# Fourth expert tile: more of its dots placed behind the projections, fewer under the attention

### Which function is being tuned?

```python
x = layer_norm_affine(DEEPNORM_ALPHA * x + g1[:, None] * mix, p['ln1_g'], p['ln1_b'])
ffn = peer_ffn(modulate(x, sh2, sc2), p['peer_w_q'], p['peer_subkeys'], p['peer_u'], p['peer_v'])
...
def expert_block(args):
    xt, e, g = args
    act = jax.nn.gelu(jnp.einsum('td,tkd->tk', xt, jnp.take(u_tab, e, axis=0)), approximate=False) * g
    return jnp.einsum('tk,tkd->td', act, jnp.take(v_tab, e, axis=0))
```

### Which lines change?

When the dots of tile 3 are dealt out, a projection counts twice its cost; items of `CHAIN` count nothing, as before. The stretch, its end and all other placements are the same. Only this tile is dealt with `pace`.

```diff
 def pace(x):
 
-    return 0 if x[0] in CHAIN else cost(x)
+    return 0 if x[0] in CHAIN else 2 * cost(x) if x[0] == "proj" else cost(x)
```

### Where does the old version spend its time?

The page is one execution under the profiler, slowest core; times in us unless marked ns, Lnnn a source line. Parts: engine busy times, 40 slices in busy tenths (PEclk is TensorE's granted clock), DMA queues, the critical chain, the costliest instruction groups (busy, mean ns, idle before and its releaser), DMA issues.

```text
span 2946.5 us, 29767 instructions
## 1 busy us (share of the span) xinstructions
PE 2155.9 (73%) x9748; PEld 1253.7 (43%) x9748; DVE 1733.3 (59%) x4340; ACT 544.1 (18%) x1603; POOL 1417.8 (48%) x1284
## 2 busy tenths in 40 slices
PE   7999968989892623454568579988988676676666
PEld 3677535756460300233345235766545232232223
DVE  1224796651347879755552555885144888766665
ACT  2221113331110100111111111332011322222121
POOL 0000645433447876776745653564355444544442
PEclk9999978979996866777888899889999898989898
DMA  9864999978889999999999989797899999999996
GB/s 393 324 210 151 391 382 343 403 282 327 308 315 362 383 408 409 410 409 409 409 410 364 409 350 392 293 342 279 334 365 390 395 421 421 418 389 422 422 421 278
DMA packets 259352, 1071.13 MB, mean 364 GB/s; under 512 B 29312, under 2 KB 32256, under 8 KB 225664
## 3 DMA queue, kind: packets, MB, share of 16 engines
q0 software_dynamic: 184320, 805.39, 69.2%
q1 hardware_dynamic: 71712, 253.28, 22.5%
q10 hardware_dynamic: 3168, 10.55, 0.9%
HBM read 1065.80 MB, written 3.31 MB: 363 GB/s over the span
## 4 chain that ended last, share of the span: by engine, by line
PE 43%; DMA 26%; DVE 15%; POOL 9%; issue 5%; ACT 1%; SPq 0%; ACTq 0%; DVEq 0%; POOLq 0%
PE psum L988 8%; DMA ring<-in_peer_uv,experts 7%; PE psum L977 7%; DMA work<-in_peer_v,v_experts 5%; PE psum L893 5%; PE psum L882 5%; PE psum L1147 5%; DMA work<-in_peer_uv,experts 5%; POOL ring L1910 5%; POOL work L1910 4%; DMA ring<-in_peer_v,v_experts 4%; DVE ring L1459 3%; PE psum L1129 3%; PE psum L1013 3%; DMA work<-in_peer_u,experts 2%
## 5 line engine op out<-in xcount | busy, mean ns | idle before, releaser
L1910 POOL DMA_INDIRECT ring<-in_peer_u,experts x391 | 469.7, 1201 | 636.2 <-DVE experts L1710 292.7
L1910 POOL DMA_INDIRECT ring<-in_peer_v,v_experts x385 | 383.8, 997 | 371.1 <-PE psum L882 251.6
L882 PE MATMUL psum<-ring,z 128*32 128x512 f32 x1540 | 247.0, 708 | 136.4 <-DMA ring<-in_peer_v,v_experts 93.5
L988 PE MATMUL psum<-work,wring 128*128 128x256 f32 (+1 forms) x1744 | 329.3, 349 | 1.1 <-DVE work L1810 0.8
L893 PE MATMUL psum<-work,wring 128*128 128x512 f32 x448 | 238.7, 680 | 124.6 <-ACT wring L1193 124.5
L1459 DVE CUSTOM_DVE_ANT_0 ring<-ring,h2a 128x1024 f32<-128x1024 f32 x256 | 305.8, 1221 | 21.6 <-DMA ring<-in_peer_u,experts 20.6
L988 PEld LDWEIGHTS psum<-work,wring 128*128 128x128 f32 x1744 | 288.2, 200 | 54.2 <-issue 18.6
L893 PE MATMUL psum<-ring,wring 128*128 128x512 f32 x392 | 208.3, 679 | 78.8 <-ACT wring L1193 78.8
L1910 POOL DMA_INDIRECT work<-in_peer_uv,experts x130 | 151.5, 1165 | 192.8 <-PE psum L893 180.7
L977 PE MATMUL psum<-wring,work 128*128 128x512 f32 (+1 forms) x548 | 222.8, 562 | 18.5 <-DMA wring<-in_wpack 15.5
L1910 POOL DMA_INDIRECT ring<-in_peer_uv,experts x126 | 148.5, 1179 | 153.5 <-PE psum L893 140.2
(11 more groups left out here) (206 smaller groups left out, 3030.3 us busy)
## 6 DMA issues: line engine op xcount, KB each, us to landing
wring<-in_wpack SPq DMA_DIRECT2D x388, 512.0 KB, 7.5
ring<-in_wpack SPq DMA_DIRECT2D x80, 512.0 KB, 8.2
ring<-in_peer_u,experts POOLq DMA_INDIRECT x391, 10.6
ring<-in_peer_v,v_experts POOLq DMA_INDIRECT x385, 9.0
work<-in_rows ACTq DMA_DIRECT2D x4, 1024.0 KB, 8.1
work<-in_peer_uv,experts POOLq DMA_INDIRECT x130, 12.7
work<-in_rpb ACTq DMA_DIRECT2D x2, 1024.0 KB, 11.8
work<-in_peer_v,v_experts POOLq DMA_INDIRECT x127, 21.1
```

What stands on the lines that cost most here:

```text
L882: last = nc.tensor.matmul(psum[QUARTER * c:QUARTER * (c + 1), 6 + q, :], z[:, at:at + QUARTER], row(("v", n, o))[:, 512 * q:512 * (q + 1)] ...
L988: last = nc.tensor.matmul(out[:, 0:N], w[:, k, :], v.hT[:, k, :], start=(k == 0), stop=(k == KD - 1))
L1910: pool.indirect_dma_start(dst, None, a["peer_" + what], bass.IndirectOffsetOnAxis(ap=index, axis=0)).then_inc(got[ROW_CELL[key]], 16)
```

### What were the times without the change?

| | |
|---|---|
| median of 3 runs | 2951.59 us (2947.5 to 2952.07) |
| the profiled execution | 2948.38 us, span 2946.5 us |
| busy, of the span | TensorE 2155.9 (73%), VectorE 1733.3 (59%), ScalarE 544.1 (18%), GpSimd 1417.8 (48%) |
| moved by DMA | 1071.13 MB, mean 364 GB/s |
| chain that ended last | TensorE 43%, DMA 26%, VectorE 15%, GpSimd 9%, issue 5% |

### What was predicted before the run?

TensorE was taken to bound the projections, and row transfers on a DMA at its ceiling the dots ahead of the norms. Late norms at +18 us and the attention at -15 us summed to +3 us: 2955 us, likely 2944 to 2966.

### Faster or slower?

Change in run time: +0.66%.

| | before | changed |
|---|---|---|
| median | 2951.83 us (4 runs, 2947.5 to 2954.2) | 2970.03 us (4 runs, 2967.67 to 2971.45) |
| ratio | 1 | 1.0066, 95% interval 1.0047 to 1.0085: slower by 0.66% |
| span of the profiled execution | 2946.5 us | 2968.7 us |
| busy: TensorE, VectorE | 2155.9, 1733.3 us | 2176.6, 1735.2 us |
| moved by DMA | 1071.13 MB | 1071.13 MB |

The account below looks back on a forecast made before the run.

Parts of the forecast that it names:

- TensorE bounds the projections and runs through them unbroken: Fourth tile's projections, second latent mixing: bound by TensorE, which runs unbroken for 80.16 us.
- VectorE's 14 us of idle time are not free: VectorE before the norms: the 14.21 us idle look free, but dots go at the pace of their rows' transfers.
- The 20 dots take 1.6 to 1.9 us each and end at 1841 to 1847, for about +18 us: VectorE ahead of the norms: twenty more dots end some 18 to 20 us past 1823.5, on the path, about +18 us.
- the weights' share falls off once the projections end: DMA behind the projections: an estimate that weights take less there, giving 1.6 to 1.9 us a dot instead of 2.0.
- The attention gives back about 15 us: Late attention and behind: a quarter fewer dots gives 11 us there, 3 behind, 1 for the gate's dot: about -15 us.
- Sum +3 us, 2955 us: Whole kernel: +18 us for late norms and -15 us from the attention make +3 us, forecast 2955 us.
- The other outcome that had been named: Rows land faster, norms slip only 10 us, attention gives back 20: 2942 us; faster by over 0.2% had chance 0.22.

### Why was the prediction wrong?

The change puts 58 of the fourth tile's 128 dots ahead of the norms on VectorE, where 38 were, and 65 instead of 84 into the attention. The kernel took 2970.03 us against 2951.83. The main cause: the norms stand behind these dots in VectorE's list, the dots wait for gathered rows on a saturated DMA, and so the norms start 29.8 us late (110.3 us after the start of the projections' long run instead of 80.5), while all that follows waits for them. The thinner attention returns 10.3 us. The sum is +19.5 us. With the rows of 20 of the dots left out but the dots kept, 24.4 of the 29.8 us were gone; with nothing changed but the norms put ahead of the last 13 dots, the norms started on time and the kernel was 0.19% slower than before instead of 0.66%.

Point by point:

- **TensorE bounds the projections and runs through them unbroken.** Right: its long run of matmuls took 80.15 us in both kernels.
- **VectorE's 14 us of idle time are not free, because the dots go at the pace of their rows; the norms start late, and that is on the path.** Right as a mechanism, shown by the two runs just named.
- **The 20 dots take 1.6 to 1.9 us each and end at 1841 to 1847, for about +18 us.** Sized wrong, and the larger part of the miss: they ended at 1853.5, for +29.8 us. The sum was also short by itself, as 1841 to 1847 is 18 to 24 us past 1823.5, and not 18 to 20. The first ten took 1.6 us each, up to 1825.7; the last ten took 2.8 us each. The step that failed is "the weights' share falls off once the projections end". It rises: the queue of the weights had 21.5% of the DMA engines' time in the last 14 us of the projections and 36.6% in the 30 us behind them. The weights of the gates and of what follows them come next, 4.39 MB between 1823.4 and 1853.5, and the cached context and the bias are asked for at the very end of the projections, 1.92 MB more. These 6.3 MB are 15 us of DMA at 410 GB/s. While cache and bias were under way the rows had only 27.5% of the engines' time (1827 to 1832), and 54.3% after that (1837 to 1845). The kernel before moved as much, in a stretch where no dot was waiting. With cache and bias loaded later, the norms came 5.4 us earlier, so that part of the missing 12 us is shown by a run; that the weights cost the rest is read from the queues and was not tried by itself.
- **The attention gives back about 15 us.** Sized wrong too: 10.3 us. VectorE did have 22.9 us less to do, but two of its waits for TensorE grew from 23.9 to 35.2 us in sum. In the stretches where dots were on the chain of waits, each dot less had been counted as saved in full, but TensorE was the next limit right behind it. That reason is argued from the waits and was not isolated.
- **Sum +3 us, 2955 us.** Both terms erred to the same side, by 12 and by 5 us. The other outcome that had been named, rows that land faster than reckoned and a kernel of 2942 us, lay on the wrong side: the rows landed later.

### What carries over to other kernels?

Idle time of an engine is only room for work whose inputs are there. When each piece needs a transfer, count what the DMA can land until the engine's next obligation, with all that the other queues ask for in that stretch and just behind it. Here the limit lay somewhere between 45 and 58 dots: with 45 the time could not be told from before, with 58 it was 0.66% longer. Bytes are not all that counts: the queues with work moved nearly equal numbers of packets here, so a load with larger packets on a third queue (46.9% of the engines' time between 1827 and 1832) took more of it than the gathers (27.5%). Where an engine takes its list in order, only work that is sure to be done in time belongs ahead of a step that all wait for. The surplus was cheaper behind that step, where its rows could land meanwhile: 13 dots added 18.5 us there and 29.8 us ahead of it.

### What was not expected?

- A filler can stall by way of a third engine. In the kernel with 45 dots ahead of the norms, VectorE's weighing of the first 32 dots waited 9.68 us, and in the one with 20 dots without rows 19.42 us, for a 0.22 us gelu on ScalarE that stood behind a projection's move out of PSUM. In the changed kernel the gelu stands behind an earlier projection's move and ran at 1804.01, ahead of the 38th dot's end at 1809.48, so nothing waited.
- Dots whose rows are in place start every 1.15 us, though each is recorded with 1.22 us and a read of the accumulator of 0.08 us.
